# DMA transposes from tile 8 and the three-group score schedule from step 10

## What was changed

TDMA goes from 9 to 8, so DMA transposes serve h, q, k and y from tile 8 on, and STEADY = TDMA + 2 goes from 11 to 10. The PSUM banks of tile 8 stay those of FIRST. TensorE's transpose of h of tile 8 at the end of step 7 is left out; SyncE issues it after the loads of W_out and ahead of the loads of x for tile 10 and of the first residual tiles. The third residual load comes after the loads of x for tiles 11 and 12, and the loop of SyncE starts with step 8: there it issues the transposes of q of tile 8, of h of tile 9 and of k of tile 8.

```diff
-TDMA = 9
+TDMA = 8
 ODD = (0, 1)
...
         def at(name, j):
-            return (PAIRS if j >= STEADY else LATER if by_dma(j) else FIRST)[name]
+            return (PAIRS if j >= STEADY else LATER if j > OUT1 else FIRST)[name]
...
             load_x(9)
             for kc in range(8):
                 load_out(kc)
-            load_x(10)
-            for j in range(NHALO, NHALO + XRR):
-                load_xr(j)
-            load_x(11)
...
-            for s in range(7, LAST + 2):
+            turn_h(TDMA)
+            load_x(10)
+            load_xr(NHALO)
+            load_xr(NHALO + 1)
+            load_x(11)
+            load_x(12)
+            load_xr(NHALO + 2)
+            for s in range(TDMA, LAST + 2):
                 if by_dma(s - 2):
                     turn_y(s - 2)
...
             summed(0, gate_row[:, 512:1024], "gatesum", "gate_set", 2)
             turn_k(a)
-            turn_h(a + 1, h_bank(a + 1))
             scores(b, 4)
             pv(b, 2)
```

## What the kernel has to compute

```python
mod = c @ w_ada[l] + b_ada[l]
shift, scale, gate = jnp.split(mod, 3, axis=-1)
h = rms_norm(x, norm_g[l]) * (1.0 + scale[:, None, :]) + shift[:, None, :]
proj = h @ w_in[l]                       # q | k | v | u (512 each) | z (1024)
q = rms_norm(proj[..., :o1].reshape(B, S, N_HEADS, HEAD_DIM), q_norm_g[l])
k = rms_norm(proj[..., o1:o2].reshape(B, S, N_HEADS, HEAD_DIM), k_norm_g[l])
a_out = chunk_attention(q, k, v, rel_bias[l])      # own chunk of 64 and 8 chunks to the left
p_out = multiscale_pool(u, w_pool[l], pool_scale[l])
y = jnp.concatenate([a_out, p_out], axis=-1) * jax.nn.silu(z)
x = x + gate[:, None, :] * (y @ w_out[l])
```

## Where the time went without the edit

| | |
|---|---|
| time, median of 3 runs | 676.7 us (676.61 to 677.41) |
| span of the profiled execution, slowest core | 677.4 us (cores 670.4 to 677.4) |
| granted TensorE clock of the cores | 0.982 to 0.997 |
| TensorE matmul (PE) | 624.1 us busy, 92% |
| VectorE (DVE) | 464.5 us, 69% |
| ScalarE (ACT) | 373.2 us, 55% |
| GpSimd (POOL) | 218.4 us, 32% |
| chain that ended last | PE 75%; DMA 7%; DVE 7%; issue 6%; ACT 3%; POOL 2% |

### One profiled run, no edit

The page is one execution under the profiler, slowest core; times in us unless marked ns, Lnnn a source line. Parts: engine busy times, 40 slices in busy tenths (PEclk is TensorE's granted clock), DMA queues, the critical chain, the costliest instruction groups (busy, mean ns, idle before and its releaser), DMA issues.

```text
span 677.4 us, 17487 instructions; the slowest of 8 cores (670.4 to 677.4 us)
## 1 busy us (share of the span) xinstructions
PE 624.1 (92%) x5901; PEld 355.4 (52%) x5976; DVE 464.5 (69%) x624; ACT 373.2 (55%) x665; POOL 218.4 (32%) x263
## 2 busy tenths in 40 slices
PE   5876989877899899999999999999999999999985
PEld 2333746544455555555555555555555555555552
DVE  4355358786576577777777777777777777777663
ACT  0234676655455565556655555665665555565561
POOL 3024354257422233333333333332233233332210
PEclk9998999999999899999999999999999999999998
DMA  8999994463545545454555445644445455434332
GB/s 226 312 187 296 220 275 166 126 186 95 157 109 125 134 131 134 109 139 131 100 130 129 131 122 122 134 129 124 130 123 133 133 127 132 104 96 100 103 102 118
DMA packets 95166, 97.94 MB, mean 145 GB/s; under 512 B 75364, under 2 KB 75876, under 8 KB 94952
## 3 DMA queue, kind: packets, MB, share of 16 engines
q1 hardware_dynamic: 89176, 75.32, 42.6%
q0 software_dynamic: 5904, 21.50, 12.6%
HBM read 67.69 MB, written 16.78 MB: 125 GB/s over the span
## 4 chain that ended last, share of the span: by engine, by line
PE 75%; DMA 7%; DVE 7%; issue 6%; ACT 3%; POOL 2%; DVEq 0%; SPq 0%; ACTq 0%; POOLq 0%
PE bank L450 36%; PE bank L580 15%; PE bank L460 7%; PE O L556 6%; PE Sc L530 4%; DMA sb_shared<-w_ada 2%; DMA sb_xt<-xh 2%; DVE sb_shared L1145 2%; PE bank L530 1%; PE bank L622 1%; DMA sb_qT<-sb_qkn 1%; PE bank L497 1%; DMA sb_Wb<-w_in 1%; ACT sb_shared L956 1%; DVE sb_xt L1079 1%
## 5 line engine op out<-in xcount | busy, mean ns | idle before, releaser
L450 PE MATMUL bank<-sb_Wb,sb_hT 128*128 128x512 bf16 x1283 | 305.4, 380 | 14.9 <-DVE sb_shared L1128 3.5
L450 PEld LDWEIGHTS bank<-sb_Wb,sb_hT 128*128 128x128 bf16 x1352 | 125.4, 98 | 149.0 <-issue 15.4
L956 ACT ACTIVATE sb_shared<-sb_shared 128x1024 bf16<-128x1024 f32 x96 | 101.2, 1054 | 71.8 <-DVE sb_shared L1145 70.9
L580 PE MATMUL bank<-sb_Wob,sb_late 128*128 128x512 bf16 x491 | 117.3, 382 | 5.4 <-DMA sb_late<-sb_late 3.1
L1379 POOL TENSOR_TENSOR sb_rq<-sb_ssq,sb_mhalf 128x8 f32<-128x8 f32 x32 | 58.2, 1819 | 185.7 <-DVE sb_ssq L1091 185.7
L1145 DVE TENSOR_TENSOR sb_shared<-Sc,sb_biasT 128x1024 f32<-128x1024 f32 x70 | 85.5, 1222 | 42.8 <-PE Sc L530 41.5
L953 ACT ACTIVATE sb_shared<-Sc,sb_bcol 128x256 bf16<-128x256 f32 x152 | 59.6, 476 | 43.3 <-PE Sc L530 43.3
L580 PEld LDWEIGHTS bank<-sb_Wob,sb_late 128*128 128x128 bf16 x496 | 46.1, 98 | 59.1 <-issue 6.9
L1385 POOL TENSOR_TENSOR sb_rq<-sb_ssq,sb_mhalf 128x8 f32<-128x8 f32 x36 | 61.6, 1710 | 35.9 <-DVE sb_ssq L1097 31.5
L556 PEld LDWEIGHTS O<-sb_Vaug,sb_shared 128*128 128x128 bf16 x1280 | 55.9, 98 | 30.2 <-issue 5.4
L556 PE MATMUL O<-sb_Vaug,sb_shared 128*128 128x65 bf16 x1280 | 66.1, 194 | 4.3 <-ACT sb_shared L956 3.4
(11 more groups left out here) (92 smaller groups left out, 669.2 us busy)
## 6 DMA issues: line engine op xcount, KB each, us to landing
sb_xt<-xo SPq DMA_DIRECT2D x32, 512.0 KB, 5.3
sb_xr<-xo SPq DMA_DIRECT2D x32, 512.0 KB, 6.2
out<-sb_xr POOLq DMA_DIRECT2D x31, 512.0 KB, 6.5
sb_shared<-w_ada SPq DMA_DIRECT2D x17, 512.0 KB, 11.6
sb_Wb<-w_in POOLq DMA_DIRECT2D x10, 512.0 KB, 15.8
sb_xt<-xh SPq DMA_DIRECT2D x4, 512.0 KB, 11.8
sb_shared<-w_uT SPq DMA_DIRECT2D x4, 512.0 KB, 7.6
sb_Wob<-w_ada SPq DMA_DIRECT2D x4, 512.0 KB, 36.0
```

Source lines behind the costliest of these rows:

```text
L450: m = pe.matmul(bank[b][:, :], lhsT=hT[j % 3][:, kc, :], rhs=Wb[:, n, kc, :], start=(kc == 0), stop=(kc == 7))
L580: m = pe.matmul(bank[b][:, :], lhsT=yT[j % NYT][:, kc * 128:(kc + 1) * 128], rhs=Wob[:, kc, n * 512:(n + 1) * 512], start=(kc == 0), stop= ...
L956: act.activation(out=pT[n % NPT], in_=sbb[(biased(j, u) - 1) % 2], func=AF.Exp).then_inc(S["p_set"], 1)
```

## Measured

The edit hardly moved the run time (+0.34%).

The changed kernel took 679.5 us (median; the kernel before 676.7 us), 1.0034 times the time before, 95% interval 1.0018 to 1.0051: slower by about 2.3 us, as 0.0034 * 676.7 us = 2.3 us. The ratio leaves out a slow execution of 744.8 us, in which the cores of one die ran at a granted clock of 0.86 to 0.89 and the others at 0.99; the two medians lie 2.8 us apart, inside the interval (1.2 to 3.5 us).

What follows compares the result with a forecast made beforehand. TensorE was taken to bound the kernel almost everywhere, and a chain of VectorE, GpSimd and TensorE where the change acts. The terms -2.1 - 0.3 + 3.7 = +1.3 us gave 678.0 us, range 675.2 to 680.0 us.

Steps and rivals of the forecast that it cites:

- An old step gives way to a three-group step: On TensorE's path, one old step of 19.46 us is replaced by a three-group step of 17.33 us: -2.1 us.
- The transposes of tile 8 leave TensorE: Transposes of h, q, k, y leave TensorE, their copies leave ScalarE, mostly beside waits for VectorE: -0.3 us.
- The folds slide, as qT lands late: Step 8: VectorE scales late qT first, so bias addition, two folds and tile 4's output projection slide 3.7 us, no slack.
- The sum: Whole kernel: -2.1 - 0.3 + 3.7 = +1.3 us, so 678.0 us; chance of slower by over 0.2% 0.42.
- The strongest way to the other side: Step 8: qT within 2 us of issue, or slide partly absorbed: near 675.0 us; chance of faster by over 0.2% 0.2.

## Afterwards

### Why the kernel became slower, and where the prediction was right and wrong

The main cause: the changed kernel took 1.0034 times as long as the kernel before because in step 8 VectorE reaches the scaling of qT of tile 8 before qT has landed, and stands there for 3.7 to 4.1 us. Step 8 grew by 4.8 us, and steps 9 to 12 gave back 2.0 us (70.85 against 72.87 us on a core without an extra wait). Behind the scaling in VectorE's order are a bias addition and the fold of the gate into row block 6 of W_out; behind that fold is GpSimd's fold of block 7; and behind both is TensorE's output projection of tile 4 (a tile is 128 tokens; qT is its transposed q). With the scaling moved behind the fold, and nothing else changed, step 8 took 26.37 us in place of 30.89 us (before the change: 26.11 us), and the kernel 0.9968 of the time before in place of 1.0034. With the transpose of q issued ahead of the third residual load step 8 took 26.43 us, and the kernel 0.998 of the time before (0.9946 to 1.0014). The three-group schedule from step 10, with the DMA transpose of y but without those of h, q and k of tile 8, took 0.9954 of the time before; the early transposes without the schedule took 1.006.

Point by point:

- **An old step gives way to a three-group step: forecast -2.1 us.** Right in size: steps 10 to 12 took 16.80 + 17.33 + 17.33 = 51.46 us in place of 19.44 + 16.80 + 17.40 = 53.64 us on a core of the kernel before that has no extra wait in step 11, so -2.2 us, of which step 9, 0.16 us longer, takes a little back. It was read as the schedule's own worth, and that is only part of it: with y of tile 8 transposed by DMA but the old schedule kept, step 10 took 18.18 us, so 19.44 - 18.18 = 1.26 us come from y leaving TensorE. The schedule itself gives 0.7 us: steps 9 to 12 took 71.54 us without it and 70.85 us with it, the transposes being the same.
- **The transposes of tile 8 leave TensorE: forecast -0.3 us.** Wrong for h, q and k: nothing was gained by them (what y gave is in the term above). Step 7, without the transpose of h, took 21.62 us against 21.63 us, and step 8, with the stall of VectorE taken away, 26.37 us against 26.11 us (26.12 to 26.21 us on the three cores whose clock did not fall). In the kernel before the transposes of q and k lie inside waits for VectorE. This is TensorE there, core 3 (start us, us, idle before and releaser):

```profile
157.41 0.38 PE L468 MATMUL bank<-sb_ident,sb_qkn 128*128 128x128 bf16 x4
158.77 0.40 PE L530 MATMUL Sc<-sb_qT,sb_kT 64*128 64x128 bf16 x8 [0.97 <-DVE sb_shared L1145]
159.56 0.38 PE L483 MATMUL bank<-sb_ident,sb_qkn 128*128 128x128 bf16 x4 [0.39 <-DVE sb_qkn L1114]
160.82 0.40 PE L530 MATMUL Sc<-sb_qT,sb_kT 64*128 64x128 bf16 x8 [0.88 <-DVE sb_shared L1145]
```

  After the change the same two score groups stand where they stood, 2.05 us apart, and the transposes have become idle time (core 3 of the kernel after):

```profile
157.34 0.40 PE L533 MATMUL Sc<-sb_qT,sb_kT 64*128 64x128 bf16 x8 [1.20 <-DVE sb_shared L1147]
159.39 0.40 PE L533 MATMUL Sc<-sb_qT,sb_kT 64*128 64x128 bf16 x8 [1.65 <-DVE sb_shared L1147]
159.72 0.43 PE L559 MATMUL O<-sb_Vaug,sb_shared 128*128 128x65 bf16 x8
159.99 1.89 PE L453 MATMUL bank<-sb_Wb,sb_hT 128*128 128x512 bf16 x8
161.72 0.42 PE L559 MATMUL O<-sb_Vaug,sb_shared 128*128 128x65 bf16 x8
161.97 1.46 PE L583 MATMUL bank<-sb_Wob,sb_late 128*128 128x512 bf16 x6
165.62 0.38 PE L583 MATMUL bank<-sb_Wob,sb_late 128*128 128x512 bf16 x1 [2.19 <-DVE sb_Wob L1185]
168.11 3.60 PE L583 MATMUL bank<-sb_Wob,sb_late 128*128 128x512 bf16 x9 [2.12 <-POOL sb_Wob L1404]
```

- **The folds slide, as qT lands late: forecast +3.7 us, with no slack.** The mechanism was right, link by link: the transpose of q was issued right behind the third residual load, which follows GpSimd's third fold; it landed after 3.6 to 4.0 us (4.4 us was forecast); TensorE's waits in the output projection of tile 4 grew from 1.3 us to 2.19 + 2.12 = 4.31 us on core 3. By itself the slide cost 29.32 - 26.11 = 3.2 us, 0.5 us less than forecast, read on the two cores (0 and 1) whose clock was full behind the folds.
- **TensorE's clock was left out of the sum.** On the six other cores step 8 took 30.8 to 31.4 us, 1.4 to 2.1 us more. Every one of them ran at about half clock, 1.2 GHz, right behind the wait for the folds. The granted clock of core 3 of the kernel after (stretch, its us, PE busy, PEclk, DMA share, GB/s):

```profile
158.00:166.00 8.00, 4.41 (x39) 1.00 0.32 83
166.00:168.00 2.00, 0.00 (x0) 0.94 0.00 0
168.00:171.00 3.00, 2.89 (x7) 0.50 0.04 8
```

  TensorE had stood through the two waits above, and its next nine matmuls took 3.60 us (3.60 against 2.10 us for the same nine on core 0, at full clock): 1.5 us. In the kernel before only cores 0 and 7 fell below full clock in step 8, both ahead of the folds. The fall behind the folds goes with the stall: with the scaling moved, or with the transpose of q issued earlier, it is seen on none of the 8 cores, with the early transposes alone on 6. Another fall, ahead of the folds, is seen on cores 0, 1 and 4 to 7, after the waits of 1.20 and 1.65 us; it hides inside the wait for the folds, as cores 0 and 1 have it and still have the shortest step. The Trainium skill, "TensorE: Matmul & The Clock Gate", Part 1, says that the half rate is the default and that activity releases it. By that rule the trace agrees: on core 3 the clock fell while TensorE stood idle (0.94 in the stretch from 166 to 168 us) and was full again from 172 us, after it had been busy since 168.1 us.
- **The sum: forecast +1.3 us, measured about +2.3 us (1.2 to 3.5 us by the interval).** The direction was right and the size low. The term that was mis-sized is step 8: forecast -0.3 + 3.7 = +3.4 us, while it grew by 4.8 us in the median of the cores and by 4.3 us in their mean (30.61 - 26.31). In the median the half clock adds 30.89 - 29.32 = 1.6 us, and the rest, 29.32 - 26.11 = 3.2 us, is 0.2 us under the 3.4 us: the 0.3 us were not saved, and the slide was 0.5 us shorter. Steps 8 to 12 together: 101.78 - 100.02 = +1.8 us. Steps 13 to 33 add 366.1 - 364.8 = +1.3 us in the one execution of each that was traced; the sum had no term for them.
- **The strongest way to the other side, a qT that lands within 2 us or a slide that is absorbed, did not occur.** Near 675.0 us was named for it, though the sum's own terms give 676.7 - 2.1 - 0.3 = 674.3 us. Where the slide was taken away, the kernel took 0.998 of the time before with the transpose of q issued earlier (qT landed after 2.4 us; the interval includes 1) and 0.9968 with the scaling moved: 675.3 and 674.5 us on the scale of 676.7 us.

The Trainium skill, "Perfetto Trace Analysis", Tensor Engine Instruction, notes that ScalarE, VectorE and GpSimd issue strictly first in, first out. The trace agrees: the bias addition, whose scores had been ready since 159.8 us on core 3, started only after the scaling, at 163.1 us.

What stays open: on four of the eight cores of the kernel before step 11 took 17.6 to 20.0 us and not 16.8 us, and on no core of the kernel after, which has such longer steps later, in step 14 for instance (17.58 to 18.95 us on four cores, before at most 17.40 us). What makes steps 13 to 33 longer with the early transposes was not tested: 366.1 us against 364.8 us in the changed kernel, 367.8 and 369.7 us in the two kernels without the stall, and 364.9 us with the schedule alone. Neither was the clock tested apart from the waits that precede it.

### What to carry to other kernels

An instruction that consumes a DMA result belongs in an engine's order where the data has surely landed, and behind everything that others wait for: here a 0.35 us scaling that no other engine needed until the next step held up three engines. When a transfer moves to a shared issuing queue, look up which unrelated wait now stands ahead of it: the transpose of q waited for a gate fold through a residual load. And work that an engine does inside a wait gives nothing back when it is moved away (h, q and k), while work on its path does (y, 1.26 us); the busy share of that engine does not tell this, the timeline of the stretch does.

### What the runs showed of the hardware

- A DMA transpose of 128x512 bf16 landed 2.4 to 2.5 us after its issue when it was issued ahead of a 512 KB load, and 3.6 to 4.0 us when it was issued right behind one on the same engine.
- Taking away transposes that filled waits left TensorE with waits of 1.20 and 1.65 us in place of 0.97, 0.39 and 0.88 us, and the granted clock fell to half on 6 of 8 cores there (before the change on 2 of 8). That the one causes the other is not shown: in the three other kernels without those transposes it fell there on 5, 6 and 7 cores, in the one that kept them on 4, of which two stood at 0.81 already.
- At half clock eight matmuls of 512 columns took 3.60 us (kernel after, core 0, the line below), at full clock 1.89 us (core 3, above).

```profile
160.04 3.60 PE L453 MATMUL bank<-sb_Wb,sb_hT 128*128 128x512 bf16 x8
```

- The Trainium skill, "TensorE: Matmul & The Clock Gate", Part 1, gives 426.7 ns from start to start at 512 columns cold and 215.7 ns warm. The trace agrees: (3.60 - 1.89) / 8 = 0.214 us more for each matmul, and the page's two figures differ by 0.211 us.
